# A layer with product-key experts: thirty-two extra tokens by gathered rows in both expert stages

### What does this kernel compute?

```python
# per token: 8 heads, two sets of 128 keys, the best 16 x 16 pairs, the best 16 of those
ids = take_along_axis(cand_ids, pos)          # 8 * 16 = 128 experts of a token
g = softmax(best)                             # their gates
h = gelu(einsum('td,thkd->thk', x, u_tab[ids]))   # first expert stage
w = g * h                                     # weighted activations
y = einsum('thk,thkd->td', w, v_tab[ids])         # second (value) stage
x = layer_norm(ALPHA * x + y)
```

### What was edited?

The 32 extra tokens go by rows in the value stage too. `NV`, `TV` and all that is named after them are replaced by `NX` (32) and `TU` (352): tiles for weights, results and the table in DRAM are 352 columns wide, 32 rows for the extra tokens are gathered in place of 16, and the schedule `V_ROWS` spreads 160 rows in place of 144 over the 16 groups. The scatter of finished weights for 16 tokens goes, with its copies and waits, and the third tile of the scatter covers 96 partitions in place of 128. The product of activation and gate gets two buffers and a semaphore of its own, which frees the tile that was read two instructions earlier. VectorE makes the product, its high and its low part, as before.

```diff
-NV = 16
-TV = TD - NV
...
-V_ROWS = {"first": (0, 0, 0, 1, 2, 2, 2, 2), "second": (1, 1, 1, 2, 1, 2, 1, 2), "loop": (1, 1, 1, 1, 2, 1, 1, 1),
-          "eve": (1, 2, 1, 2, 1, 2, 1, 2), "last": (1, 1, 1, 1, 0, 0, 0, 0)}
...
+V_ROWS = [(0, 0, 0, 1, 2, 2, 2, 2), (1, 1, 1, 2, 1, 2, 1, 2), (1, 2, 1, 2, 1, 2, 1, 2), (1, 2, 1, 2, 1, 2, 1, 2),
+          (1, 1, 1, 2, 1, 1, 1, 2), (1, 2, 1, 2, 1, 2, 1, 2), (1, 1, 1, 1, 0, 0, 0, 0)]
+V_EARLY, V_LOOPED, V_EVE, V_LAST = 4, 4, 5, 6
...
-    eg_sp = nc.dram_tensor("expert_spill", (NK, P, 2, TD), F32).ap()
+    eg_sp = nc.dram_tensor("expert_spill", (NK, P, 2, TU), F32).ap()
...
-        wt = small("wt", [P, TD])
+        wt = small("wt", [P, 2, TU])
...
-                        sp.wait_ge(w_ok, g * 8 + (8 + k + 1))
+                        sp.wait_ge(wt_ok, g * 8 + (8 + k + 1))
                         load_hg(sp.snap(g * 4 + (6 + k // 2)), k // 2 % 2)
...
+                here = slice(0, min(P, TU - a * P))
                 nc.gpsimd.indirect_dma_start(
-                    eg_flat, bass.IndirectOffsetOnAxis(ap=goff[:, a, n:n + 1], axis=0),
-                    gval[:, a, n:n + 1], None).then_inc(put[a], 16)
-
-            def extra_gates():
...
-                if n == 3 * NTG + RING:
-                    extra_gates()
...
-                            mm = three(ps[bank][:, 0:TV], whi[:, s, t], wlo[:, s, t],
-                                       xwhi[q][:, k, 0:TV], xwlo[q][:, k, 0:TV], k == 0, k == 7)
+                            mm = three(ps[bank][:, 0:TU], whi[:, s, t], wlo[:, s, t],
+                                       xwhi[q][:, k], xwlo[q][:, k], k == 0, k == 7)
...
-            value_group(0, 0)
-            value_group(1, 1)
+            for g in range(V_EARLY):
+                value_group(g, g % 2)
             sum_extra()
-            with pe.Fori(1, 7) as i:
+            with pe.Fori(V_EARLY // 2, 7) as i:
...
-                        else:
-
-                            act.activation(hst[:, u, TU:TD], ones[:, 0:NX], ACT.Copy)
-                        act.activation(hst[:, u, 0:TU], ps[u][:, 0:TU], ACT.Gelu_apprx_tanh).then_inc(evac5, 1)
+                        act.activation(hst[:, u], ps[u][:, 0:TU], ACT.Gelu_apprx_tanh).then_inc(evac5, 1)
...
-                v = slice(0, TV)
-                dve.tensor_tensor(wt[:, v], hg[:, s, k % 2, 0, v], hg[:, s, k % 2, 1, v], ALU.mult)
-                dve.drain()
-                dve.tensor_copy(xwhi[q][:, k, v], wt[:, v])
-                dve.drain()
-                dve.tensor_tensor(xwlo[q][:, k, v], wt[:, v], xwhi[q][:, k, v].bitcast(F32), ALU.subtract
+                dve.tensor_tensor(wt[:, k % 2], hg[:, s, k % 2, 0], hg[:, s, k % 2, 1], ALU.mult).then_inc(wt_ok, 1)
+
+            def expert_weights(g, k, q, ahead=False):
+                weights_product(g, k, ahead)
+                dve.drain()
+                dve.tensor_copy(xwhi[q][:, k], wt[:, k % 2])
+                dve.drain()
+                dve.tensor_tensor(xwlo[q][:, k], wt[:, k % 2], xwhi[q][:, k].bitcast(F32), ALU.subtract
                                   ).then_inc(w_ok, 1)
...
-            add_values(0, 0, first=True)
-            add_values(1, 1, second=True)
-            with dve.Fori(0, 3) as i:
-                for c in range(4):
-                    add_values(4 * i + (2 + c), c % 2, i=i, c=c)
-            add_values(14, 0, eve=True)
-            add_values(15, 1, last=True)
+            for g in range(V_EARLY):
+                add_values(g, g % 2, g)
+            with dve.Fori(0, 5) as i:
+                for q in range(2):
+                    add_values(2 * i + (V_EARLY + q), q, V_LOOPED, i)
+            add_values(14, 0, V_EVE)
+            add_values(15, 1, V_LAST)
```

More of the change, by code:

```diff
@@ L81 @@
 RING = 4
-NV = 16
-TV = TD - NV
-NVJ = P // NV
-NVP = NP // NVJ
-NVR = NVP + NP
-V_ROWS = {"first": (0, 0, 0, 1, 2, 2, 2, 2), "second": (1, 1, 1, 2, 1, 2, 1, 2), "loop": (1, 1, 1, 1, 2, 1, 1, 1),
-          "eve": (1, 2, 1, 2, 1, 2, 1, 2), "last": (1, 1, 1, 1, 0, 0, 0, 0)}
[L92 to L97, removed]
 NXP = NP // NJ
 NUP = NXP + NP
+V_ROWS = [(0, 0, 0, 1, 2, 2, 2, 2), (1, 1, 1, 2, 1, 2, 1, 2), (1, 2, 1, 2, 1, 2, 1, 2), (1, 2, 1, 2, 1, 2, 1, 2),
+          (1, 1, 1, 2, 1, 1, 1, 2), (1, 2, 1, 2, 1, 2, 1, 2), (1, 1, 1, 1, 0, 0, 0, 0)]
+V_EARLY, V_LOOPED, V_EVE, V_LAST = 4, 4, 5, 6
+V_PER = sum(V_ROWS[V_LOOPED])
+V_START = [sum(sum(r) for r in V_ROWS[:n]) for n in range(V_EARLY + 1)]
+V_START += [V_START[V_LOOPED] + 10 * V_PER]
+V_START += [V_START[V_EVE] + sum(V_ROWS[V_EVE])]
+assert V_START[V_LAST] + sum(V_ROWS[V_LAST]) == NUP
+assert V_START[V_LOOPED] % 4 == 0 and 2 * V_PER % 4 == 0 and V_START[V_EARLY - 1] >= NXP
 NTG = 24
@@ L114 @@
 assert sorted(PUT_ORDER) == [(a, n) for a in range(TD // P) for n in range(NP)]
-FIRST_EXTRA = PUT_ORDER.index((2, 0))
 LEAD = 2
@@ L172, in build @@
         swlo = at("swlo", o_s + 16 * KB, [P, NH, T], F32R)
-        xwhi = [at(f"xwhi{i}", o, [P, 8, TD], F32R) for i, o in enumerate((o_s, o_ahi))]
-        xwlo = [at(f"xwlo{i}", o + 12 * KB, [P, 8, TD], F32R) for i, o in enumerate((o_s, o_ahi))]
+        xwhi = [at(f"xwhi{i}", o, [P, 8, TU], F32R) for i, o in enumerate((o_s, o_ahi))]
+        xwlo = [at(f"xwlo{i}", o + 12 * KB, [P, 8, TU], F32R) for i, o in enumerate((o_s, o_ahi))]
         yacc = at("yacc", o_s + 24 * KB, [P, D])
@@ L201, in build @@
         gcol = small("gcol", [P, TD // P])
-        sel = small("sel", [P, NV])
+        sel = small("sel", [P, NX])
         o_phase = c[0]
@@ L226, in build @@
         junk = small("junk", [P, P])
-        zero = small("zero", [P, TD])
+        zero = small("zero", [P, TU])
         assert c[0] <= size
@@ L293, in build @@
         hx = small("hx", [P, NXP])
-        xv = small("xv", [P, 2, NVP])
         goff = small("goff", [P, TD // P, NP], U32)
@@ L302, in build @@
         c[0] = o_route
-        hg = small("hg", [P, 2, 2, 2, TD])
-        wt = small("wt", [P, TD])
+        hg = small("hg", [P, 2, 2, 2, TU])
+        wt = small("wt", [P, 2, TU])
         o_route_end = c[0]
         c[0] = max(c[0], o_after_ln + 8 * KB)
-        hst = small("hst", [P, 2, TD])
+        hst = small("hst", [P, 2, TU])
         msum2 = at("msum2", o_after_ln, [P, T])
@@ L396, in build @@
         hx_gelu = sem("hx_gelu")
-        hx_w = sem("hx_w")
-        xw_in = sem("xw_in")
         rows_used = sem("rows_used")
@@ L409, in build @@
         yacc_used = sem("yacc_used")
+        wt_ok = sem("wt_ok")
         w_ok = sem("w_ok")
@@ L448, in _ @@
                 sp.dma_start(eg_sp[bass.ds(k4, 4), :, 1].rearrange("k p t -> p k t"),
-                             zero[:].unsqueeze(1).broadcast_to((P, 4, TD))).then_inc(zero_out, 16)
+                             zero[:].unsqueeze(1).broadcast_to((P, 4, TU))).then_inc(zero_out, 16)
             with sp.Fori(NK // 4, (U1 + U1T) // 2) as i:
@@ L547, in _ @@
             nc.gpsimd.memset(zero[:], 0.0)
-            nc.gpsimd.iota(gcol[:], [[P, TD // P]], base=TD, channel_multiplier=1,
+            nc.gpsimd.iota(gcol[:], [[P, TD // P]], base=TU, channel_multiplier=1,
                            allow_small_or_imprecise_dtypes=True)
@@ L581, in spread_picks @@
                                    ).then_inc(xg_in, 16)
-                for j in range(NVJ):
-                    pool.dma_start(xv[j * NV:(j + 1) * NV, 0], xsrc[P - NV:P, 0, j * NVP:(j + 1) * NVP]
-                                   ).then_inc(xg_in, 16)
             def put_gate(a, n):
@@ L592, in put_gate @@
                     pool.wait_ge(put[a], 16 * n)
+                here = slice(0, min(P, TU - a * P))
                 nc.gpsimd.indirect_dma_start(
-                    eg_flat, bass.IndirectOffsetOnAxis(ap=goff[:, a, n:n + 1], axis=0),
-                    gval[:, a, n:n + 1], None).then_inc(put[a], 16)
-            def extra_gates():
[L599 to L606, removed]
+                    eg_flat, bass.IndirectOffsetOnAxis(ap=goff[here, a, n:n + 1], axis=0),
+                    gval[here, a, n:n + 1], None).then_inc(put[a], 16)
             def put_gates(n):
-                if n == 3 * NTG + RING:
-                    extra_gates()
                 these = [j for j in range(PUTS) if PUT_ROW[j] == n]
@@ L637, in first_gates @@
                     if n >= 2:
-                        pool.wait_ge(w_ok, 2 * n - 2)
+                        pool.wait_ge(wt_ok, 2 * n - 2)
                     pool.dma_start(hg[:, n % 2], eg_sp[2 * n:2 * n + 2].rearrange("k p c t -> p k c t")
@@ L645, in gather_v @@
                 pool.wait_ge(blk_done, B6)
-                for n in range(NVR):
+                for n in range(NUP):
                     if n >= RING:
                         pool.wait_ge(rows_used, NUP + n - RING + 1)
-                    at_col = xv[:, 0, n:n + 1].bitcast(U32) if n < NVP else idx[:, n - NVP:n - NVP + 1]
+                    at_col = xg[:, 0, n:n + 1].bitcast(U32) if n < NXP else idx[:, n - NXP:n - NXP + 1]
                     nc.gpsimd.indirect_dma_start(
```

(66 more changed lines are left out.)

### What does the profiler show before the change?

The page is one execution under the profiler, slowest core; times in us unless marked ns, Lnnn a source line. Parts: engine busy times, 40 slices in busy tenths (PEclk is TensorE's granted clock), DMA queues, the critical chain, the costliest instruction groups (busy, mean ns, idle before and its releaser), DMA issues.

```text
span 3915.7 us, 55382 instructions
## 1 busy us (share of the span) xinstructions
PE 3752.5 (96%) x19704; PEld 3385.4 (86%) x19704; DVE 2638.2 (67%) x4122; ACT 1228.7 (31%) x1541; POOL 1672.8 (43%) x1048
## 2 busy tenths in 40 slices
PE   8999999999998999998898998899999999999999
PEld 7888888878886889997888888889999999999777
DVE  3555555534313899876676776668899898998732
ACT  4334444441114223443322222222222222222442
POOL 4444444434442446687666665532222222222143
PEclk9999999999999999998998999899999999999999
DMA  5344333424432224687887888778888888887332
GB/s 188 129 128 134 126 126 126 134 99 143 151 121 82 97 90 160 255 314 292 290 317 277 301 315 291 278 286 346 326 328 329 322 333 319 337 331 303 129 105 78
DMA packets 187404, 865.15 MB, mean 221 GB/s; under 512 B 29680, under 2 KB 70832, under 8 KB 97840
## 3 DMA queue, kind: packets, MB, share of 16 engines
q1 hardware_dynamic: 98128, 502.51, 36.0%
q0 software_dynamic: 57696, 323.79, 21.8%
q10 hardware_dynamic: 31488, 37.76, 2.7%
HBM read 800.79 MB, written 63.11 MB: 221 GB/s over the span
## 4 chain that ended last, share of the span: by engine, by line
PE 65%; DVE 13%; issue 6%; DVEq 6%; DMA 5%; POOL 4%; ACT 1%; ACTq 0%; SPq 0%; POOLq 0%
PE bank L670 21%; PE bank L671 21%; PE bank L672 21%; DMA raw<-ws 4%; DVEq L1661 3%; POOL expert_spill L593 3%; DVE yacc L1679 1%; DVEq L1676 1%; DVE wlo L1583 1%; DVE hot L1529 1%; POOL urows L624 1%; DVE sc L1392 1%; DVE res L1731 1%; DVE yx L1691 1%; PE quad L713 1%
## 5 line engine op out<-in xcount | busy, mean ns | idle before, releaser
L1044 ACT ACTIVATE whi<-raw 128x1024 fp32r<-128x1024 f32 x784 | 819.0, 1058 | 2531.9 <-PE bank L672 1284.2
L670 PE MATMUL bank<-ahi,whi 128*128 128x352 f32 (+1 forms) x3968 | 1445.1, 364 | 72.0 <-issue 32.0
L671 PE MATMUL bank<-alo,whi 128*128 128x352 f32 (+1 forms) x3968 | 1432.9, 361 | 33.8 <-issue 33.4
L672 PE MATMUL bank<-ahi,wlo 128*128 128x352 f32 (+1 forms) x3968 | 1431.5, 361 | 24.7 <-issue 24.3
L568 POOL TENSOR_TENSOR wlo<-raw,whi 128x1024 fp32r<-128x1024 f32 x316 | 787.7, 2496 | 1068.5 <-ACT whi L1044 1056.4
L670 PEld LDWEIGHTS bank<-ahi,whi 128*128 128x128 f32 x3968 | 762.0, 192 | 176.3 <-issue 71.8
L671 PEld LDWEIGHTS bank<-alo,whi 128*128 128x128 f32 x3968 | 762.7, 192 | 120.6 <-issue 48.1
L672 PEld LDWEIGHTS bank<-ahi,wlo 128*128 128x128 f32 x3968 | 762.0, 192 | 114.7 <-issue 37.6
L1583 DVE TENSOR_TENSOR wlo<-raw,whi 128x1024 fp32r<-128x1024 f32 x472 | 574.6, 1221 | 281.5 <-ACT whi L1044 198.7
L670 PE MATMUL bank<-xwhi,whi 128*128 128x368 f32 x2048 | 675.7, 330 | 9.4 <-DVE wlo L1583 7.5
L671 PE MATMUL bank<-xwlo,whi 128*128 128x368 f32 x2048 | 674.2, 329 | 0.0
(11 more groups left out here) (231 smaller groups left out, 2618.5 us busy)
## 6 DMA issues: line engine op xcount, KB each, us to landing
raw<-ws SPq DMA_DIRECT2D x394, 1024.0 KB
hg<-expert_spill SPq DMA_DIRECT2D x58, 768.0 KB
expert_spill<-zero SPq DMA_DIRECT2D x32, 768.0 KB, 8.0
expert_spill<-hst ACTq DMA_DIRECT2D x128, 192.0 KB
gate_spill<-gout ACTq DMA_DIRECT2D x32, 256.0 KB, 2.0
gl<-gate_spill SPq DMA_DIRECT2D x32, 256.0 KB, 2.7
expert_spill<-gval,goff POOLq DMA_INDIRECT x384
hg<-expert_spill POOLq DMA_DIRECT2D x6, 768.0 KB, 4.8
```

Of the source, the lines that this page charges most:

```text
L670: pe.matmul(ps_out, hi, xh, start=first, stop=False)
L671: pe.matmul(ps_out, hi, xl, start=False, stop=False)
L672: return pe.matmul(ps_out, lo, xh, start=False, stop=last)
L1044: act.activation(whi[:, s], raw[:, s // 2, s % 2], ACT.Copy).then_inc(hi_done, 1)
```

### What were the times without the change?

| what | value |
|---|---|
| time, median of 3 runs | 3914.87 us (3913.03 to 3915.0) |
| profiled execution: its time, its span | 3917.55 us, 3915.7 us |
| TensorE (PE) busy | 3752.5 us, 96% |
| weight loads (PEld) busy | 3385.4 us, 86% |
| VectorE (DVE) busy | 2638.2 us, 67% |
| GpSimd (POOL) busy | 1672.8 us, 43% |
| ScalarE (ACT) busy | 1228.7 us, 31% |
| moved by DMA | 865.15 MB, mean 221 GB/s |

### What did the forecast say?

The prediction took VectorE's work to bound the value stage. Looped groups +5, third and fourth +10, first and last two -3, first expert stage -5, a few for clock and DMA: +9, giving 3924 us, range 3897 to 3952.

### What happened to the run time?

Change in run time: +0.71%.

The changed kernel takes 3948.61 us (median of 13 runs, 3937.19 to 3956.82), the kernel before 3916.99 us in the runs beside it (13 runs, 3909.6 to 3947.06): ratio 1.0071, 95% interval 1.0051 to 1.0091, so 28 us slower (0.0071 x 3917), give or take 8.

What follows compares the result with a forecast made beforehand.

Steps and rivals of the forecast that it cites:

- TensorE would need 61 us a group at 352 columns, but VectorE has no room to follow: Value stage: narrower matmuls cut TensorE from 63.9 to 61 us a group, 46 us in all, but VectorE needs about 61.8 already.
- The looped groups at 64 to 65 us, 0 to +10 us together: Value stage, ten looped groups: with ten rows in place of nine VectorE needs 63.7 us; +5 in the sum.
- Twelve rows in the third and fourth groups cost +5 each, +10: Value stage: these two groups go from nine to twelve rows and take 69 us each, some +5 each, +10.
- The first two and last two groups keep their rows and save 3: Value stage: the first two and last two groups have unchanged rows and may save 3 us together.
- One more row of traffic a group adds waits: Value stage: DMA, busy 0.85, gets one more 1 MB row a group, adding waits; a few us together with clock.
- TensorE that waits is granted less of its clock: Value stage: waiting TensorE is granted less clock, 0.91 where busy 180.9 of 200 us; a few us together with DMA.
- The first expert stage gives back 5: First expert stage: smaller scatters (128 to 96 partitions), fewer small copies, TensorE's idle time and clock may give back 5 us.
- The way to the other side, VectorE's true waits hiding more than read, 3890 us: Value stage rival: VectorE's true waits hide more, looped groups follow TensorE to 62 us, some 3890 us; faster given 0.26.

### Why was the prediction right in its direction and too small in its size?

The forecast was 3924 us, 9 us slower, in a range of 3897 to 3952; measured were 3948.61 us, inside the range near its end, and by the ratio 28 us slower. The width of the range took in the miss: the sum was 19 us too small.

**Main cause.** VectorE runs its list in order, and the added rows stand in it between the low parts of the two blocks of a weight unit. They hold back the second low part, and with it the release of the unit's buffer and the next load into it, 8.5 to 8.8 us in the traced chain. That unit then lands late: ScalarE waits for it, VectorE for ScalarE, and TensorE for VectorE's low parts. Moving only that low part ahead of the rows, with the same work and bytes, takes the changed kernel from 1.0071 to 0.9973 of the kernel before, 38 us. In the profiles VectorE's waits for ScalarE in the value stage fall with it from 38.7 to 9.4 us, and the stage is 30.4 us shorter. The same move gives the kernel before 11 us (0.9972). So 27 of the 28 us are what that order costs the changed kernel over what it cost the kernel before; each of the three ratios is known to 0.2% or 8 us, so the 27 are known to some 14 us.

Step by step:

- *TensorE would need 61 us a group at 352 columns, but VectorE has no room to follow.* Right. TensorE ran the first group, which has no row in its first three eighths, in 61.50 us, and the looped ones in 64.9 us on average. With the matmuls put back to 368 columns the changed kernel took 1 us more by the ratios.
- *The looped groups at 64 to 65 us, 0 to +10 us together.* Right, +6.8 us. VectorE's need was put at 63.7 us; with its waits for weights removed by moving the low part it showed 64.3 us. A row was 2358 ns, as read before (2355). The Trainium skill's page "VectorE: DVE Perf Modes", section "Side-by-side: where the cycles go for N=2048 bf16", gives about 2293 ns for 2048 bf16 elements at one a cycle; the float32 rows of this trace agree to 3%.
- *Twelve rows in the third and fourth groups cost +5 each, +10.* This is the step that failed: they cost +18.8. The sum added the rows' durations to VectorE's own work, took its waits for weights as room that the rows would fill, and got 69 us a group; measured were 74.9 and 74.5. VectorE's work and drains came out as summed, 69.8 us a group (149.39 us less 9.8 us of waits, halved). The term put at nothing is the wait: VectorE waited 9.8 us for weights in these two groups, where the kernel before had 5.6, since the reload of a weight unit hangs on the low part behind the rows. With the low part ahead of the rows these waits are gone and the two groups take 67.7 and 69.5 us. With one row fewer in each VectorE worked 4.7 us less and waited 4.4 us more, and the two took 148.79 us instead of 149.39.
- *The first two and last two groups keep their rows and save 3.* The first two saved 4.0, but the last two lost 3.6: the fifteenth group has the same twelve rows as before and took 71.8 us instead of 66.0. With the low part moved it takes 67.9 us.
- *One more row of traffic a group adds waits.* A smaller part. With the bytes of 16 rows gone 7 us came back, no more than the noise of two ratios; with their work on VectorE gone 23 us, with both 35 us (1.0071 - 0.9981). A likely reading is that both act on the same loop, one on the load and one on what stands before it; that bytes shorten a load was not shown. The share of busy DMA sets no bound by itself: with the low part moved it is 0.93 in the looped groups, over 0.87, and they are faster.
- *TensorE that waits is granted less of its clock.* Little of it: the granted clock was on the mean 0.96 of the full 2.4 GHz in the third and fourth groups, where TensorE idled 15 of 149 us, and 1.00 in the looped ones, though it idled 28 of 649 us there. Nor did the lower clock set the time of the two groups, since VectorE never waited for TensorE in them.
- *The first expert stage gives back 5.* Neither shown nor refuted. The value stage began at 2640.07 us, 7.8 us later than before, but with the same first stage it began between 2619.7 and 2640.1 us in the seven profiles of the changed kernel and its variants, against 2632.3 and 2637.7 us with that of the kernel before: means of 2628 and 2635 us, 7 us apart in a spread of 20.
- *The way to the other side, VectorE's true waits hiding more than read, 3890 us.* It did not come. In the looped groups the waits for weights fell only from 11.6 to 8.5 us, while over the value stage they stayed the same, 38.6 us before and 38.7 after; before, they hid behind TensorE, which was busy all but 2 of 643 us in the looped groups. With the low part moved they are gone from the looped groups, and VectorE's own work still keeps those at 64.3 us.

What stays open is the last 6 us between the two kernels once both have the low part moved: the profiles of the value stage show them (64.3 us on VectorE against 64.0 on TensorE in the looped groups, and the groups of twelve rows), the timed runs are level within 0.3%. The second buffer for the product of activation and gate, part of the change, was not run by itself.

### What carries over to other kernels?

When work is added to an engine that runs in order, ask first what stands behind it in that engine's list, and whose buffer or load hangs on that; then add up durations. An engine's sum gives the floor (here some 64 us in a group of ten rows), and the place of the new work decides how far above it the kernel lands: ahead of a step that frees a double buffer, the added rows of two groups cost 18.8 us where their durations gave 10; behind it, with the same twelve rows, those groups ran 12.2 us shorter. The Trainium skill's page "Trainium Kernel Development and Optimization", section "Best Practices", asks for double buffers to overlap transfers with compute. In this kernel the two buffers did so only when the step that frees one came early enough: with the rows ahead of that step VectorE waited 9.8 us for weights in the two groups, with the rows behind it not at all.

### What did the runs show that was not expected?

The first expert stage, with not one instruction different, gave its first result within 1.1 us (1457.4 to 1458.5 us) and ended 20 us apart from profile to profile (2619.7 to 2640.1 us, in the changed kernel and six kernels that vary it only in the value stage). That is as much as the spread of the changed kernel's single times, 20 us (3937.19 to 3956.82), and hides terms of 5 us in that stage. And leaving out the work and the bytes of 16 rows together (0.9981) gained no more than moving one step ahead of the rows with nothing left out (0.9973).
